# A shared ring of four PSUM banks for attention's K, V and Q projections, masks by multiplication in all head groups, and spread loads of the merged heads

**Trace summary.** One profiled execution on the slowest core, in us unless ns is written; L12 is line 12 of the kernel. 1 busy time (PEld: TensorE's weight loads), 2 busy tenths in 40 slices (PEclk: granted clock), 3 DMA queues, 4 the chain that ended last, 5 costly groups with the idle time before them and its releaser, 6 DMA issues.

```text
span 1541.0 us, 26407 instructions; the slowest of 8 cores (1519.7 to 1541.0 us)
## 1 busy us (share of the span) xinstructions
PE 1440.1 (93%) x7159; PEld 709.2 (46%) x7300; DVE 666.9 (43%) x1039; ACT 645.6 (42%) x2266; POOL 757.9 (49%) x802
## 2 busy tenths in 40 slices
PE   4999999899999899898599999998999999999998
PEld 2444444455555455444244444443444444444443
DVE  4646766455455677675223333320310311301454
ACT  5833333466677788777422222223013022023222
POOL 3746777556666677785231222236035045054544
PEclk9999999878889999999799999999999999999999
DMA  9974566735554789998782213297330331101454
GB/s 259 231 152 93 105 116 121 101 70 108 102 106 103 137 157 161 173 183 144 117 113 90 55 21 89 76 138 122 55 55 5 51 55 30 26 15 28 120 121 117
DMA packets 240687, 158.72 MB, mean 103 GB/s; under 512 B 160672, under 2 KB 218912, under 8 KB 240544
## 3 DMA queue, kind: packets, MB, share of 16 engines
q1 hardware_dynamic: 195232, 109.15, 31.3%
q0 software_dynamic: 45312, 47.88, 22.3%
HBM read 148.09 MB, written 19.14 MB: 109 GB/s over the span
## 4 chain that ended last, share of the span: by engine, by line
PE 70%; DMA 7%; ACT 6%; issue 6%; POOL 5%; DVE 5%; SPq 2%; POOLq 0%; ACTq 0%; DVEq 0%
PE pz L857 39%; PE ps L857 21%; PE pt L857 3%; DMA sb_actT<-sb_rb 2%; PE po L857 2%; POOL sb_kf L1676 2%; DMA sb_qT<-sb_qkf 2%; ACT sb_E L1348 2%; DMA sb_actT<-sb_xnE 2%; ACT pz L1310 1%; PE ps L1067 1%; ACT sb_rb L1295 1%; DVE sb_tA L1494 1%; POOL sb_qf L1687 1%; DVE sb_tB L1496 1%
## 5 line engine op out<-in xcount | busy, mean ns | idle before, releaser
L857 PE MATMUL pz<-sb_wb,sb_hT_own 128*128 128x512 bf16 x1337 | 327.2, 393 | 16.1 <-ACT sb_vaug L1330 11.5
L1645 POOL TENSOR_TENSOR sb_aT<-sb_rl 128x512 bf16<-128x512 f32 x128 | 133.6, 1046 | 243.8 <-ACT sb_rl L1220 243.7
L857 PE MATMUL pz<-sb_actT,sb_wu 128*128 128x512 bf16 x1003 | 222.2, 381 | 7.2 <-ACT sb_rl L1220 4.9
L857 PE MATMUL ps<-sb_wdn,sb_aT 128*128 128x512 bf16 x1005 | 222.9, 379 | 3.0 <-DVE sb_x_t L1576 2.0
L857 PEld LDWEIGHTS pz<-sb_wb,sb_hT_own 128*128 128x128 bf16 x1384 | 148.7, 111 | 153.9 <-issue 26.3
L1220 ACT ACTIVATE sb_rl<-pz 128x512 f32<-128x512 f32 x128 | 76.4, 597 | 319.1 <-PE pz L857 305.3
L857 PEld LDWEIGHTS pz<-sb_actT,sb_wu 128*128 128x128 bf16 x1024 | 100.3, 98 | 128.5 <-issue 8.9
L1576 DVE TENSOR_TENSOR sb_x_t<-ps,sb_x_t 128x512 f32<-128x512 f32 x64 | 44.1, 691 | 265.3 <-PE ps L857 265.3
L857 PEld LDWEIGHTS ps<-sb_wdn,sb_aT 128*128 128x128 bf16 x1024 | 100.1, 98 | 123.1 <-issue 2.5
L1761 POOL TENSOR_TENSOR sb_qkf<-sb_tA,sb_tB 128x512 bf16<-128x512 f32 x69 | 95.9, 1390 | 65.7 <-DVE sb_tB L1496 63.6
L1348 ACT ACTIVATE sb_E<-ps,sb_rsK 128x128 bf16<-128x128 f32 x384 | 104.5, 383 | 56.0 <-PE ps L1067 56.0
(11 more groups left out here) (204 smaller groups left out, 2244.3 us busy)
## 6 DMA issues: line engine op xcount, KB each, us to landing
sb_tab<-atabs SPq DMA_DIRECT2D x69, 128.0 KB, 3.9
scr_att<-sb_ut SPq DMA_DIRECT2D x32, 264.0 KB, 2.8
sb_wb<-w_in POOLq DMA_DIRECT2D x8, 1024.0 KB, 21.1
sb_xt<-x_own SPq DMA_DIRECT2D x16, 512.0 KB, 4.6
sb_wu<-w_up POOLq DMA_DIRECT2D x8, 1024.0 KB, 13.7
sb_wdn<-w_down POOLq DMA_DIRECT2D x8, 1024.0 KB, 18.3
y<-sb_ot SPq DMA_DIRECT2D x16, 512.0 KB, 2.9
sb_wb<-w_in POOLq DMA_DIRECT2D x24, 256.0 KB, 4.8
```

What stands on the lines that cost most here:

```text
L857: ins = pe.matmul(out, l, r, start=(i == 0), stop=(i == n - 1))
L1645: pool.tensor_tensor(out=k.aT[:, j, tg * 512:(tg + 1) * 512], in0=k.rl1[u % 2][:], in1=k.rl1[u % 2][:], op=ALU.mult).then_inc(k.e_aT, 1)
```

**Timings so far.**

| what | value |
|---|---|
| time, median of 3 runs (lowest to highest) | 1534.81 us (1530.58 to 1546.06) |
| profiled execution | 1542.09 us, span of its slowest core 1541.0 us |
| spans of the eight cores | 1519.7 to 1541.0 us |
| TensorE busy over the span | 1440.1 us (93%) |
| VectorE, ScalarE, GpSimd busy | 43%, 42%, 49% |
| granted TensorE clock of the eight cores | 0.966 to 0.986 |
| TensorE busy, 600 to 660 us | 54.16 of 60 us |
| TensorE busy, 660 to 720 us | 51.80 of 60 us |
| TensorE busy, 720 to 780 us | 42.74 of 60 us |
| TensorE busy, 780 to 840 us | 59.74 of 60 us |

**Reference program.**

```python
h = rmsnorm(x, g_mix);  z = h @ w_in            # rq rk rv rg | aq ak av | gate logits
ret = (silu(rg) * group_rmsnorm(chunked_retention(rot(rq), rot(rk), rv))) @ w_ret_out
aq = rotate(rmsnorm(aq, q_gain));  ak = rotate(rmsnorm(ak, k_gain))      # 4 heads of 128
for g, (window, dilation) in enumerate(((128, 1), (512, 4), (2048, 16))):
    # blocks of 128 strided positions: own block and the one before
    s = (q @ k^T) * hd ** -0.5;  s = where(0 <= dist <= 128, s, -inf)
    o_g, lse_g = softmax(s) @ v, logsumexp(s)
o = sum_g softmax_g(lse) * o_g
x = x + (sig(gate_r) * ret + sig(gate_a) * (o @ w_att_out)) @ w_o
x = x + relu(rmsnorm(x) @ w_up) ** 2 @ w_down
return x + sig(rmsnorm(x) @ w_pg) * (p @ w_pp)
```

**Patch.** K, V and Q projections, in the order in which they come, take turns in four banks (`pz0`, `pz1`, `pz2`, `pt`) from the 21st projection on; each waits for the last reader of the projection four before it. Group 0 multiplies its exponentials by the mask on VectorE as the other groups do, and the mask matmuls, the tile `am` and its making are gone; `U` stands 4.5 us behind `S` in all groups (3.4 in group 0 before), `ob` 5.6 (4.5 before). The first four merged tiles are brought back by one DMA transpose in each of four steps (8 to 11 of group 0) instead of four in a row at step 5. The first gate matmuls wait for the squares of their own bank only.

```diff
-                        ev += [(s, "S", q), (s + 0.5, "ex", q), (s + (4.5 if g else 3.4), "U", q), (s + (5.1 if g else 4.0), "ut", q)]
-                        if g:
-                            ev += [(s + 1.8, "mk", q)]
-                        if q == 2 * NT - 3:
-                            ev += [(s + 3.0, "am", 0)]
+                        ev += [(s, "S", q), (s + 0.5, "ex", q), (s + 4.5, "U", q), (s + 5.1, "ut", q), (s + 1.8, "mk", q)]
                         if g == 1:
                             ev += [(s - 5.0, "ut_in", q)]
                         if g == 0:
-                            ev += [(s - (14.0 if j == 0 else 7.5), "mg_in", j), (s + 4.5, "ob", j), (s + 7.6, "ob_st", j)]
-                            if j == 5:
-                                ev += [(s + 8.0, "oT_in", 0)]
+                            ev += [(s - (14.0 if j == 0 else 7.5), "mg_in", j), (s + 5.6, "ob", j), (s + 7.6, "ob_st", j)]
+                            if 8 <= j < 12:
+                                ev += [(at + 1.75 + LAG_DT + 0.01, "oT_part", j - 8)]
...
-        self.zb = [self.pz[0][:], self.pz[1][:], self.pt[:].bitcast(F32)]
+        self.zb = [self.pz[0][:], self.pz[1][:], self.pz[2][:], self.pt[:].bitcast(F32)]
...
-def z_slot(n):
-
-    return n % 2 if n < 12 else n % 3
...
+def proj_list():
+
+    out = []
+    for m, st in enumerate(ATT.steps):
+        out += [("zk", m, st["nk"]), ("zv", m, m)]
+        if st["own"]:
+            out += [("zq", m, st["nq"])]
+    return out
+
+
+PROJ = proj_list()
+P_RING = 20
+
+
+def bank_of(p):
+
+    kind, _, n = PROJ[p]
+    if p < P_RING:
+        return 2 if kind == "zv" else n % 2
+    return (p + 2) % 4
...
+def bank_free(k, p):
+
+    u = bank_before(p)
+    if u is not None:
+        kind, _, n = PROJ[u]
+        return (k.b_vc if kind == "zv" else k.b_sq), n + 1
+    return ((k.r_kB, NT2), (k.r_qB, NT), (k.r_sil, 2 * NT), (k.r_aT, RB_PE))[bank_of(p)]
...
-            head_proj(k.zb[z_slot(n)], st, k.wK if what == "zk" else k.wQ).then_inc(k.b_z, 1)
+            pe.wait_ge(*bank_free(k, PROJ_AT[(what, i)]))
+            head_proj(k.zb[Z_BANK[n]], st, k.wK if what == "zk" else k.wQ).then_inc(k.b_z, 1)
...
-            if i >= 1:
-                pe.wait_ge(k.b_vc, i)
-            else:
-                pe.wait_ge(k.r_sil, 2 * NT)
-            head_proj(k.pz[2], st, k.wV).then_inc(k.b_v, 1)
+            pe.wait_ge(*bank_free(k, PROJ_AT[(what, i)]))
+            head_proj(k.zb[V_BANK[i]], st, k.wV).then_inc(k.b_v, 1)
...
-                added = i >= 2 * NT
-                if added:
-
-                    if i == 2 * NT:
-                        pe.wait_ge(k.c_am, 2)
-                    am = k.am[:, 256:512] if i == 2 * NT else k.am[:, 0:256]
-                    pe.matmul(k.ps[pr][:], k.ident[:], am.unsqueeze(1).to_broadcast([128, 2, 256]), start=True, stop=False)
...
-                                        k.qT[i % 3][:, h * 128:(h + 1) * 128], start=not added, stop=not added or c0 == 384)
+                                        k.qT[i % 3][:, h * 128:(h + 1) * 128], start=True, stop=True)
...
-                if i < 2 * NT:
-                    pe.wait_ge(k.b_P, i + 1)
-                else:
-                    pe.wait_ge(k.b_E, 2 * i + pr + 1)
+                pe.wait_ge(k.b_P, i + 1)
...
                     if which == 0:
                         pe.wait_ge(k.w_g, 192)
-                        pe.wait_ge(k.b_sq, ATT.n)
+                    pe.wait_ge(k.b_sq, ATT.n - 2 + which)
...
-        if tg == 0:
-            for i in range(2):
-                sp.wait_ge(k.m_out[i], 16 * 2)
...
+        if what == "oT_part":
+            sp.wait_ge(k.m_out[i % 2], 16 * (i // 2 + 1))
+            sp.dma_start_transpose(out=k.oTg[0][:, :, i * 128:(i + 1) * 128], in_=k.scr_o[i]).then_inc(k.g_oT[0], 16)
```

More of the change, by code:

```diff
@@ L529, in tiles @@
         self.qgs = tile("qgs", [128, 768], F32)
-        self.at -= 1024
-        self.am = tile("am", [128, 512], BF16)
         self.tab = ring("tab", [128, 256], F32, 3)
@@ L621, in sems @@
         self.c_gain = s("c_gain")
-        self.c_am = s("c_am")
         self.c_bg = s("c_bg")
@@ L743, in sems, with bank_before @@
         self.f_out = [s("f_out%d" % i) for i in range(2)]
-def z_slot(n):
-    return n % 2 if n < 12 else n % 3
-def z_prev(n):
-    before = [u for u in range(n) if z_slot(u) == z_slot(n)]
-    return before[-1] if before else None
+def proj_list():
[12 more added lines that the diff above has]
+    return (p + 2) % 4
+PROJ_AT = {(kind, m): p for p, (kind, m, _) in enumerate(PROJ)}
+Z_BANK = {n: bank_of(p) for p, (kind, _, n) in enumerate(PROJ) if kind != "zv"}
+V_BANK = {m: bank_of(p) for p, (kind, m, _) in enumerate(PROJ) if kind == "zv"}
+def bank_before(p):
+    same = [u for u in range(p) if bank_of(u) == bank_of(p)]
+    return same[-1] if same else None
+def bank_free(k, p):
[4 more added lines that the diff above has]
+    return ((k.r_kB, NT2), (k.r_qB, NT), (k.r_sil, 2 * NT), (k.r_aT, RB_PE))[bank_of(p)]
 N_D = 2 * NT
@@ L1029, in pe_program @@
             pe.wait_ge((k.w_k if what == "zk" else k.w_q)[gi % 2], (16, 64, 80)[gi])
[L1030 to L1035, removed]
-            else:
-                pe.wait_ge(k.r_qB, NT)
-            head_proj(k.zb[z_slot(n)], st, k.wK if what == "zk" else k.wQ).then_inc(k.b_z, 1)
+            pe.wait_ge(*bank_free(k, PROJ_AT[(what, i)]))
+            head_proj(k.zb[Z_BANK[n]], st, k.wK if what == "zk" else k.wQ).then_inc(k.b_z, 1)
         if what == "zv":
             pe.wait_ge(k.w_v[gi % 2], (16, 64, 80)[gi])
-            if i >= 1:
-                pe.wait_ge(k.b_vc, i)
-            else:
-                pe.wait_ge(k.r_sil, 2 * NT)
-            head_proj(k.pz[2], st, k.wV).then_inc(k.b_v, 1)
+            pe.wait_ge(*bank_free(k, PROJ_AT[(what, i)]))
+            head_proj(k.zb[V_BANK[i]], st, k.wV).then_inc(k.b_v, 1)
         if what == "S":
@@ L1309, in act_program @@
                 hs = slice(h * 128, (h + 1) * 128)
-                ins = act.activation(out=k.zb[z_slot(i)][:, hs], in_=k.zb[z_slot(i)][:, hs], func=AF.Square,
+                ins = act.activation(out=k.zb[Z_BANK[i]][:, hs], in_=k.zb[Z_BANK[i]][:, hs], func=AF.Square,
                                      accum_out=k.ss4[i % 3][:, h:h + 1])
@@ L1329, in act_program @@
                 act.wait_ge(k.b_U, 2 * ATT.reader(i - VR) + 2)
-            act.copy(out=k.vaug[i % VR][:, :, 0:128], in_=hv(k.pz[2][:], 4, 128)).then_inc(k.b_vc, 1)
+            act.copy(out=k.vaug[i % VR][:, :, 0:128], in_=hv(k.zb[V_BANK[i]], 4, 128)).then_inc(k.b_vc, 1)
         if what == "ex":
@@ L1483, in dve_program @@
         if what == "ab":
-            z = k.zb[z_slot(i)]
+            z = k.zb[Z_BANK[i]]
             if i == 0:
@@ L1767, in pool_program @@
             load(w[2][:, c:c + 2, :], colw(k.w_in, c0, 512)[:, c:c + 2, :], sem[0])
[L1768 to L1773, removed]
         if what == "w_part":
```

**Outcome.** Change in run time: -1.4%.

The changed kernel takes 1516.19 us (median of 4 runs, 1513.31 to 1517.92). Run beside it, the kernel before takes 1540.43 us (1530.58 to 1549.58). The ratio is 0.9858 with a 95% interval of 0.9815 to 0.9901, so the change makes the kernel 1.4% faster, some 22 us; from 1534.81 us, the time that the forecast started from, to 1516.19 it is 18.6 us. Ratios and their intervals leave out the runs in which the cores of one die ran at a lower clock, and the medians of the experiments keep them, so where the two differ the ratio decides.

A forecast was written before the change was run, and what follows sets the result against it. TensorE was taken to bound attention; loads 7, banks 6 and masks 4 us sum to 17, less a little for the fuller queue: 1534.8 - 16 = about 1519 us, 8 times in 10 between 1507 and 1534.

The forecast's parts named there:

- the spread loads: Group 0: TensorE's 6.30 us stand behind four transposes and 2.3 us of slow matmuls mostly go; 7 of 8.6 us.
- the shared banks: V's bank returns after four projections instead of two or three, so TensorE waits less for V's copy; 6 of 12.7 us.
- taking the masks off TensorE: Group 0: 32 mask matmuls, each delaying the next by about 0.22 us, leave TensorE; 4 of 7 us gained.
- less 1: Deduction for VectorE's fuller queue: gains of 17 us, less a little, became 16 us off 1534.8.
- 6 us of 12.7: Waits for V's copy, 7.9 us from 540 us on and 4.8 before; 6 counted as gain, as some move to K's bank.
- the lower level: Group 0, after the stand for Q's transpose: matmuls at the lower clock make the next step 9.2 us instead of 6.9, another 2.3.
- The fear that the tighter reuse of K's bank would bring waits back: K's bank comes back after four projections instead of five, so some of V's waits move there; no separate size given.
- VectorE's price: Group 0: a product of about 0.85 us in each of 16 steps brings VectorE to 6.4 us against TensorE's new 6.5.
- K's square and its bank: Group 0: nearly full VectorE's delays reach K's square and the bank behind it; 4 of the masks' 7 us counted.
- bound by TensorE's stream: Group 0: steps repeat every 6.9 us with hardly a gap, so work removed and gaps closed on TensorE come off the time.

**Why the total was right and two of its three terms were not.**

The forecast was 1519 us, from three gains: 7 us for the spread loads, 6 for the shared banks, 4 for taking the masks off TensorE, less 1. Measured are 1516.19 us, ratio 0.9858 (0.9815 to 0.9901). The direction and the total hold; the shares do not. Measured one by one they are about 4 to 7 us for the loads, 15 to 19 for the banks and nothing for the masks. That the total came so near is in part luck: 4 us too many for the masks and up to 3 for the loads stood against 9 to 13 too few for the banks.

**The main cause is the ring of banks.** The kernel before with the ring alone has the ratio 0.9903, some 15 us; the changed kernel with the old banks (three for K and Q, one for V) has 0.9984, against 0.9858 with the ring, 19 us. The mechanism was the forecast's, V's single bank comes free too late: TensorE projects K, V, K, V, Q, so V's single bank comes up again after two or three projections, and its copy stands in ScalarE's order behind K's squares. With the copy moved ahead of those squares and the banks as before, the waits for V in group 2 fell from 9.0 to 10.4 us a core to 0.9 to 2.5, and the kernel got 8 us faster (ratio 0.9929 against 0.9984). The steady pairs of steps, 10.36 us for 10.40, hardly gained from it, as `U` then waited for the mask product; with the ring they take 9.7. One pair of group 2 on a core of the kernel before:

```profile
404.06 0.57 ACT L1330 CAST sb_vaug<-pz 128x512 bf16<-128x512 f32 x1
...
404.77 1.92 PE L857 MATMUL pz<-sb_wb,sb_hT_own 128*128 128x512 bf16 x8 [0.45 <-ACT sb_vaug L1330]
```

The copy starts at 404.06, behind four squares that began at 402.95, and the next projection starts 0.14 us after its end.

**The step that failed there is the size, 6 us of 12.7, for 15 to 19 measured.** First, the sum of waits was read on the slowest core, whose granted clock was 0.84 in group 2 (310 to 475 us): its projections took 2.1 us instead of 1.7, so V's copy was nearly in time, and it shows 10 waits and 12.6 us where the six cores at 0.99 to 1.00 show 23 waits and 19.0 to 20.8 us. On one of these, 280 to 860 us:

```profile
PE pz L857 <- ACT sb_vaug L1330: 20.3, 23, 2.2
```

Second, half of the sum was struck off for waits that would move to K's bank. None appeared; 4.9 to 6.3 us a core of waits for V's own copy remained in the changed kernel, so some 14 us of waits went.

Third, a wait can cost more than its length. Another stretch of that core of the kernel before, a V projection at the start of a residue (the steps of one offset within the dilation) in group 1 and the next Q projection in the bank `pt`:

```profile
510.45 3.33 PE L857 MATMUL pz<-sb_wb,sb_hT_own 128*128 128x512 bf16 x8 [2.17 <-ACT sb_vaug L1330]
...
514.31 1.89 PE L857 MATMUL pt<-sb_wb,sb_hT_own 128*128 128x512 bf16 x8
```

After 2.17 us of waiting the eight matmuls took 3.33 us, the granted clock being 0.54 from 510.5 to 513.5 us, about the lower level (1.2 GHz); the eight in `pt` took 1.89. That is 1.4 us more. The Trainium skill, "TensorE: Matmul & The Clock Gate", section "Wait — 56ns, not 53.3ns?", gives a spacing of 426.7 ns for 512 columns at the low level and 215.7 at the high one; eight of them are, as an estimate, 3.4 and 1.7 us. The trace is near: 3.33 us, and 1.72 us from the start of the eight in `pt` to the next matmul. This cost is the smallest of the three: the kernel before has 32 such waits of 2.2 to 2.5 us on its eight cores, behind 21 of them the eight matmuls took the usual 1.89 us and behind 11 they took 2.4 to 3.5, which comes to 0.36 us a wait and 1.4 us a core. The forecast charged the lower level to the loads only.

**The fear that the tighter reuse of K's bank would bring waits back did not come true.** The forecast let the bank of K, which comes round after four projections instead of five, take back a part of the gain. In the changed kernel TensorE never waits for a square of K or Q.

**The loads came out as forecast in their mechanism, and at 4 to 7 us for 7 in size.** With the four loads in a row again the kernel has the ratio 0.9905, about 7 us above the changed one, and a step of 14.2 to 15.9 us returns in the middle of group 0. The times themselves say 3.9 us (1520.10 and 1516.19), the length of group 0 4.7 us. With the masks on TensorE in both, spreading the loads took the kernel from 1519.15 to 1513.96 us and group 0 from 116.9 to 114.9.

**The masks' 4 us failed, and in two places.** First, VectorE's price was 0.85 us a step by the product's time in the earlier groups. In group 0 it takes up to 1.75 us, where it meets GpSimd's sums; the product of the merged heads, put off by the change, does too (1.83 us in the steady steps). Of the 384 mask products on the eight cores, the 79 that overlap no product or sum on GpSimd (`TENSOR_TENSOR`) take 0.69 us in the median and 1.06 at most; every longer one overlaps one. VectorE, with 6.4 us of work forecast for a step, needs 7.6 in the middle of group 0, and the step grew there from 6.92 to 7.62 us. The delay came in at `U`, which waits for the product, and not at K's square and its bank, as forecast. On a core of the changed kernel:

```profile
662.23 1.52 POOL L1765 TENSOR_TENSOR sb_qkf<-sb_tA,sb_tB 128x512 bf16<-128x512 f32 x1 [1.96 <-DVE sb_tB L1500]
662.54 1.75 DVE L1516 TENSOR_TENSOR sb_E<-sb_E,sb_msk 128x1024 bf16<-128x1024 bf16 x1
...
664.54 0.22 PE L1091 MATMUL po<-sb_vaug,sb_E 128*128 128x129 bf16 x1 [1.36 <-DVE sb_E L1516]
```

VectorE's product starts 0.31 us after GpSimd's sum and ends 0.54 us after it, though at its shortest it takes 0.69. The Trainium skill, "SBUF — State Buffer", section "Who interferes with whom", says that a VectorE instruction with two SBUF inputs contends with a GpSimd instruction that reads SBUF; by that rule the product would be held until the sum is over. The trace comes near: held until 663.75 us it would end at 664.44, and it ends at 664.29.

Second, the forecast took group 0 to be bound by TensorE's stream, with any work removed coming off the time. It is not. TensorE's busy time over the 16 steps of group 0 did fall as forecast, from 104.9 us with the masks on it (ring and spread loads kept) to 97.2 in the changed kernel, 7.7 us for the 7 counted; but its waits for exponentials and product rose from 3.5 to 9.4 us, those for Q's transposes hardly moved (6.2 and 6.7), and the group takes 114.9 us both ways (medians of eight cores). So the price was not 3 us of the 7, as forecast, but nearly all of it. With no mask at all, on either engine, the waits for the product are gone as well, the undisturbed steps fall to 6.14 us, and the group still takes 115.3: there waits for Q's transposes fill it, 15.0 us. `S` stands a fixed number of pieces behind the transpose that feeds it, so shorter steps leave the transpose less time. The share of DMA time over group 0 of the changed kernel reads 0.97 to 1.03 in its eight cores, so the DMA engines are about full. That the weight loads which share them make the transposes late is argued from this, and not shown by a run. So the move of the masks shows no gain here, neither the 4 us forecast nor the loss of 10 us that its longer steps suggest (ratio 0.9871 with the masks on TensorE, 0.9858 with them on VectorE, intervals about 0.009 wide, which is 13 us; with the four loads in a row and the ring in both, 0.9903 with the masks on TensorE and 0.9905 on VectorE).

**What stays open.** Group 0 also gets 6 us shorter by the ring alone (123.1 to 116.9), but only 2 when the masks are on VectorE and the loads spread (117.1 to 114.9). The wait of 2.2 us for V at its start is part of that; with the masks on TensorE the waits for transposes also fall, from 10.9 to 7.7 us, and why was not isolated. What makes the transposes late in short steps is open too.

**What to carry to other kernels.**

Give the single-buffered stage of a pipeline a share of the others' buffers before cutting work: one ring in order of use took 0.7 us off a steady pair of steps, with no byte and no instruction saved. Read a wait on several cores, and at the granted clock that the others have; here a core at a lower clock showed 12.6 us of a wait that was 20 us on the others. Before work is taken off an engine, ask what waits behind it: here 7.7 us of matmuls less came back as 5.9 us of waits for the engine that took the work over, and with that work left out too, waits for DMA transposes grew by 8.

**What the runs showed of the hardware.**

VectorE's product of two bf16 operands of 128x1024 in SBUF took 0.69 us in the median where it overlapped no product or sum on GpSimd, and 1.75 us when it began 0.31 us behind a GpSimd sum of 128x512. After 32 waits of TensorE of 2.2 to 2.5 us in the kernel before, the next eight matmuls took 1.89 us in 21 cases and 2.4 to 3.5 in 11 (granted clock 0.54 in one of these). In one of the profiled executions two cores of a die had a granted clock of 0.84 through group 2 and took 12 us longer for it than the other six, two of the same die among them; in none of the seven others did a core do so.
